# A fused decoder trunk on one core: the final norm taken by halves of a tile

### What does this kernel compute?

```python
def rms_norm(x, g):
    y = x * lax.rsqrt(jnp.mean(x * x, axis=-1, keepdims=True) + EPS)
    return y * g

x = x + merged @ w_out[i]                       # mixer
x = x + hierarchical_moe(rms_norm(x, norm_moe[i]), ...)
gate = jax.nn.sigmoid(rms_norm(x, norm_ple[i]) @ w_ple_gate[i])
x = x + gate * (p[i] @ w_ple_proj[i])
return rms_norm(x, norm_final)
```

### Which lines change?

The squares of the final norm are taken per half tile: x2's half n of tile i is squared as soon as it is complete, with the factor 1/D inside the square's scale, into x4_ms. VectorE adds the two half sums and EPS (final_mean), GpSimd makes the root. The product with the norm weight is split: GpSimd multiplies the left half of x2 by gB into xn3, without the root, and ScalarE then scales that half by the root in place; VectorE still does both factors in one instruction, for the right half alone. On VectorE the norm of tile i stands one tile later than before (behind the mean of tile i + 1). The store of a tile waits for both halves.

```diff
@@ -440,6 +440,7 @@
         pT_lo = at("pT_lo", [P, KP, S], RA + 20 * KB, F32R)
         sg = [at(f"sg{s}", [P, HALF], RA + 24 * KB + 2 * KB * s) for s in range(2)]
         junk2 = at("junk2", [P, D], RQ + 16 * KB)
+        x4_ms = at("x4_ms", [P, 4, T], RQ + 16 * KB + 2 * KB)
         xn3 = at("xn3", [P, T, D], RT + 1 * KB + 4 * KB)
         h3_hi = at("h3_hi", [P, KD, S], RO, F32R)
         h3_lo = at("h3_lo", [P, KD, S], RR, F32R)
@@ -552,6 +553,11 @@
         sg_ready = sem("sg_ready")
         x4_ready = sem("x4_ready")
         out_ready = sem("out_ready")
+        left_out_ready = sem("left_half_out_ready")
+        gained = sem("left_half_gained")
+        x4_squared = sem("x4_left_squared")
+        x4_mean = sem("x4_mean_ready")
+        x4_root = sem("x4_root_ready")
         out_done = sem("out_done")
         act_chain = sem("act_chain")
         dve_chain = sem("dve_chain")
@@ -734,6 +740,7 @@
                 load(C_TAIL + j, 0, src)
             rows_out(1, NE // 2 - 1)
             for i in range(T):
+                sp.wait_ge(left_out_ready, i + 1)
                 sp.wait_ge(out_ready, i + 1)
                 sp.dma_start(out[0, P * i:P * i + P, :], xn3[:, i, :]).then_inc(out_done, 16)
             sp.wait_ge(out_done, 16 * T)
@@ -861,8 +868,13 @@
                         .then_inc(yg_in[i], 16)
             for i in range(T):
                 root_of_ms(2, i)
+            pool.wait_ge(gB_in, 32)
             for i in range(T):
-                root_of_ms(3, i)
+                pool.wait_ge(x4_ready, i + 1)
+                pool.tensor_tensor(xn3[:, i, 0:HALF], x2[:, i, 0:HALF], gB[:, 0:HALF], ALU.mult).then_inc(gained, 1)
+            for i in range(T):
+                pool.wait_ge(x4_mean, i + 1)
+                pool.tensor_tensor(x4_ms[:, 3, i:i + 1], x4_ms[:, 2, i:i + 1], neghalf_col[:], ALU.pow).then_inc(x4_root, 1)
 
 
         @block.scalar
@@ -1161,6 +1173,21 @@
                 act.wait_ge(x3_ready, i + 1)
                 squares(2, i, x2[:, i, :], junk2)
             hi_part(C_TAIL + 4)
+
+            def half_of_square(j):
+                n, i = j // T, j % T
+                act.wait_ge(x4_ready, j + 1)
+                act.wait_ge(x4_squared, j)
+                act.activation(junk2[:, 0:HALF], x2[:, i, HALF * n:HALF * n + HALF], ACT.Square,
+                               scale=float(D) ** -0.5, accum_out=x4_ms[:, n, i:i + 1]).then_inc(x4_squared, 1)
+
+            def left_half_out(i):
+                act.wait_ge(gained, i + 1)
+                act.wait_ge(x4_root, i + 1)
+                act.activation(xn3[:, i, 0:HALF], xn3[:, i, 0:HALF], copy, scale=x4_ms[:, 3, i:i + 1])\
+                    .then_inc(left_out_ready, 1)
+
+            act.wait_ge(ss_done, 3 * T)
             for n in range(2):
                 for i in range(T):
                     j = T * n + i
@@ -1171,11 +1198,13 @@
                         act.wait_ge(x4_ready, j - 1)
 
                     act.activation(sg[j % 2][:], b[:], ACT.Sigmoid, scale=rstd[:, 2, i:i + 1]).then_inc(sg_ready, 1)
-                    if n == 1 and i > 0:
-                        act.wait_ge(x4_ready, T + i)
-                        squares(3, i - 1, x2[:, i - 1, :], junk2)
-            act.wait_ge(x4_ready, 2 * T)
-            squares(3, T - 1, x2[:, T - 1, :], junk2)
+                    if j > 0:
+                        half_of_square(j - 1)
+                    if n == 1 and i > 1:
+                        left_half_out(i - 2)
+            half_of_square(2 * T - 1)
+            left_half_out(T - 2)
+            left_half_out(T - 1)
 
 
         @block.vector
@@ -1600,11 +1629,15 @@
 
             dve.wait_ge(gB_in, 32)
 
+            def final_mean(i):
+                dve.wait_ge(x4_squared, T + i + 1)
+                dve.scalar_tensor_tensor(out=x4_ms[:, 2, i:i + 1], in0=x4_ms[:, 0, i:i + 1], scalar=EPS,
+                                         in1=x4_ms[:, 1, i:i + 1], op0=ALU.add, op1=ALU.add).then_inc(x4_mean, 1)
+
             def final_norm(i):
-                mean_sq(3, i)
-                dve.wait_ge(rstd_done, 3 * T + i + 1)
-                dve.scalar_tensor_tensor(out=xn3[:, i, :], in0=x2[:, i, :], scalar=rstd[:, 3, i:i + 1],
-                                         in1=gB[:], op0=ALU.mult, op1=ALU.mult).then_inc(out_ready, 1)
+                dve.wait_ge(x4_root, i + 1)
+                dve.scalar_tensor_tensor(out=xn3[:, i, HALF:], in0=x2[:, i, HALF:], scalar=x4_ms[:, 3, i:i + 1],
+                                         in1=gB[:, HALF:], op0=ALU.mult, op1=ALU.mult).then_inc(out_ready, 1)
 
             for n in range(2):
                 for i in range(T):
@@ -1618,7 +1651,11 @@
                         wait_full(dve, ("h3T", KD - 1))
                     dve.tensor_tensor(x2[:, i, cols], x2[:, i, cols], sg[j % 2][:], ALU.add).then_inc(x4_ready, 1)
                     if n == 1 and i > 0:
-                        final_norm(i - 1)
+                        final_mean(i - 1)
+                    if n == 1 and i > 1:
+                        final_norm(i - 2)
+            final_mean(T - 1)
+            final_norm(T - 2)
             final_norm(T - 1)
 
 
```

### What did one profiled run look like?

How to read it: one execution, slowest core, us unless ns; L and a number is a source line. 1 busy time by engine, 2 the same in 40 slices (tenths; PEclk the granted TensorE clock), 3 DMA queues, 4 the chain that set the end, 5 groups by cost and what they waited for, 6 DMA issues and landing times.

```text
span 764.5 us, 9665 instructions
## 1 busy us (share of the span) xinstructions
PE 714.8 (93%) x3423; PEld 599.2 (78%) x3423; DVE 531.8 (70%) x593; ACT 417.8 (55%) x454; POOL 93.9 (12%) x128
## 2 busy tenths in 40 slices
PE   3999999999999999999569999999999999978994
PEld 3888888888888888888458888888888888856783
DVE  4849486453365525844569999999999999966625
ACT  6482933452344342133237787777877778852713
POOL 2040411110011123000041100000000000004101
PEclk9999999999999999999669999999999999988998
DMA  8831314223122375243547999999999999787002
GB/s 241 272 112 56 111 56 143 92 97 110 56 82 97 125 270 169 96 181 141 190 133 307 379 408 408 415 408 418 418 416 414 417 410 415 319 307 266 5 1 110
DMA packets 57170, 173.33 MB, mean 227 GB/s; under 512 B 8080, under 2 KB 27056, under 8 KB 44720
## 3 DMA queue, kind: packets, MB, share of 16 engines
q1 hardware_dynamic: 47856, 146.67, 50.3%
q10 hardware_dynamic: 5824, 13.63, 4.8%
q0 software_dynamic: 3456, 12.58, 4.6%
HBM read 156.10 MB, written 16.78 MB: 226 GB/s over the span
## 4 chain that ended last, share of the span: by engine, by line
PE 82%; DVE 6%; DMA 4%; ACT 3%; issue 3%; POOL 1%; SPq 0%; POOLq 0%; DVEq 0%; ACTq 0%
PE bank L1629 25%; PE bank L1631 25%; PE bank L1630 25%; PE bank L1857 2%; DMA raw<-in_w_in_dram 1%; PE bank L1738 1%; PE bank L1891 1%; ACT whi L878 1%; PE bank L1726 1%; DVE wlo L1188 1%; DMA yg<-expert_out_scratch,slot_i 1%; PE bank L1782 1%; DMA h_scratch<-h 1%; PE bank L1728 1%; PE bank L1727 1%
## 5 line engine op out<-in xcount | busy, mean ns | idle before, releaser
L1188 DVE TENSOR_TENSOR wlo<-raw,whi 128x2048 fp32r<-128x2048 f32 x127 | 290.4, 2296 | 65.1 <-ACT whi L878 56.8
L878 ACT ACTIVATE whi<-raw 128x2048 fp32r<-128x2048 f32 x127 | 244.4, 1924 | 80.4 <-PE bank L1631 73.4
L1629 PE MATMUL bank<-hT_hi,whi 128*128 128x512 f32 x256 | 103.2, 403 | 4.1 <-DVE hT_lo L1212 4.1
L1629 PE MATMUL bank<-whi,XT_hi 128*128 128x512 f32 x256 | 103.9, 406 | 1.7 <-DVE XT_lo L1485 1.5
L1630 PE MATMUL bank<-hT_lo,whi 128*128 128x512 f32 x256 | 101.5, 396 | 0.0
L1631 PE MATMUL bank<-hT_hi,wlo 128*128 128x512 f32 x256 | 101.4, 396 | 0.0
L1631 PE MATMUL bank<-whi,XT_lo 128*128 128x512 f32 x256 | 101.0, 395 | 0.0
L1630 PE MATMUL bank<-wlo,XT_hi 128*128 128x512 f32 x256 | 100.9, 394 | 0.0
L1629 PEld LDWEIGHTS bank<-hT_hi,whi 128*128 128x128 f32 x256 | 49.3, 192 | 15.2 <-issue 4.5
L1629 PEld LDWEIGHTS bank<-whi,XT_hi 128*128 128x128 f32 x256 | 48.9, 191 | 11.5 <-DVE XT_lo L1485 1.9
L1631 PEld LDWEIGHTS bank<-hT_hi,wlo 128*128 128x128 f32 x256 | 49.1, 192 | 10.6
(11 more groups left out here) (261 smaller groups left out, 1245.0 us busy)
## 6 DMA issues: line engine op xcount, KB each, us to landing
raw<-in_w_exp_gate_dram SPq DMA_DIRECT2D x32, 1024.0 KB, 10.6
raw<-in_w_exp_up_dram SPq DMA_DIRECT2D x32, 1024.0 KB, 9.1
raw<-in_w_exp_down_dram SPq DMA_DIRECT2D x32, 1024.0 KB, 9.9
raw<-in_w_in_dram SPq DMA_DIRECT2D x18, 1024.0 KB, 5.3
expert_out_scratch<-Y SPq DMA_DIRECT2D x16, 512.0 KB, 5.9
gates_scratch<-stage ACTq DMA_DIRECT2D x16, 256.0 KB, 2.0
raw<-in_w_out_dram SPq DMA_DIRECT2D x4, 1024.0 KB, 5.1
raw<-in_w_ple_gate_dram SPq DMA_DIRECT2D x4, 1024.0 KB, 11.4
```

What stands on the lines that cost most here:

```text
L878: act.activation(whi[c % SPLIT_SLOTS][:], raw[raw_slot[c]][:], copy).then_inc(hi_ready, 1)
L1188: dve.tensor_tensor(wlo[c % SPLIT_SLOTS][:], raw[raw_slot[c]][:], whi[c % SPLIT_SLOTS][:].bitcast(F32), ALU.subtract).then_inc(lo_ready, 1)
L1629: pe.matmul(dst, lhs[0], rhs[0], start=first, stop=False)
```

### What were the times without the change?

| | us |
|---|---|
| median of three runs (lowest, highest) | 767.25 (766.26, 768.66) |
| the profiled execution's own time | 766.23 |
| its span in the profile | 764.5 |
| busy in the span: TensorE, VectorE, ScalarE, GpSimd | 714.8, 531.8, 417.8, 93.9 |

### What happened to the run time?

The kernel needs nearly the same time, 0.27% less.

Over 22 runs each, the changed kernel takes 764.18 us (median) and the kernel before 766.36 us; the ratio is 0.9973, with a 95% interval of 0.9963 to 0.9983, so 2.1 us less (1.3 to 2.8). The profiled execution after took 763.13 us, with a span of 761.4 us against 764.5 before.

The account below looks back on a forecast made before the run. Behind TensorE's last matmul only the tail counts, held back by VectorE's norms: 2.8 us gained by the last norm, 1.9 left after the stores, so 767.25 - 1.9 = 765.3 us, range 764.2 to 766.8.

Parts of the forecast that it names:

- The last product starts earlier: VectorE, last tile's product with pp: half norms, one tile later, let it start at 754.73 not 755.99, 1.26 us gained.
- The last norm is done 2.8 us earlier: VectorE's tail: after half square, mean, root and half norm, the last norm ends about 758.6 us instead of 761.41.
- The stores give part back: Final stores: tiles 1 to 3 queue at 1.3 us each, ending near 761.9 against 763.8; 1.9 us remain.
- GpSimd's products hide: GpSimd's left-half products, at most 2.3 us each, need only halves ready 10 us before, so they cost nothing.
- The half squares: Last tile's tail: half square estimated at 0.6 us, from 1.06 for a whole row, plus 0.2 to read the sum.
- The rival: ScalarE's copies between sigmoids need table loads, 1.28 us each; two mean about 0.7 us loss, 768.0 us; held unlikely.

### Why was the prediction right?

**The main cause.** Before, VectorE took each tile's final norm in one instruction of 1.28 us over 1024 columns, and that stood in the last tile's way three times: ahead of its product with pp (the projected p), which started 1.97 us after its sigmoid began; ahead of its mean; and as its own norm. For the mean, these rows of the kernel before show it:

```profile
758.12 1.28 DVE L1606 SCALAR_TENSOR_TENSOR xn<-x,rstd,gB 128x1024 f32<-128x1024 f32 x1 [0.66 <-POOL rstd L749]
759.32 0.15 DVE L1193 TENSOR_SCALAR ms<-ss 128x1 f32<-128x1 f32 x1
```

The last tile's square was done at 758.58, but its mean (759.32) stood behind the norm of the tile ahead. The change leaves VectorE 512 columns of 0.75 us each and gives the rest to GpSimd and ScalarE. With this split alone, the squares taken whole and each norm at its old place, the span ended 8.49 us after the start of the last sigmoid; before it was 10.48, with the whole change 8.61 (each from one profile and good to 0.05 us). The measured gain over 22 runs is 2.1 us (1.3 to 2.8), and the trace shows 1.87 us of it in the tail; the forecast gain was 1.9. The forecast time, 765.3 us, lies 1.1 above the measured 764.18, and 0.9 of that is where it started: the median of three runs of the kernel before was 767.25, that of 22 is 766.36.

**The last product starts earlier: right in size, half right in cause.** Forecast was a start 0.71 us after the sigmoid's; measured 0.72. It was put down to the shorter norm together with its place in VectorE's stream, one tile later. The shorter norm alone already brings it to 0.90, the later place alone to 0.72.

**The last norm is done 2.8 us earlier: right, 2.66 measured.** The forecast led from the last half square over the mean and the root of the last tile to its norm. These steps took what was forecast: that root ended 3.80 us after the last sigmoid's start where 3.83 was forecast, and a half norm of 0.75 behind it would have been done at 4.58, as forecast. (The sum puts the square's end at 757.03, where its terms, 756.14 + 0.6 + 0.2, give 756.94, and names no cause for the rest.) The missing 0.15 us, up to the measured 4.73, come from a chain that the forecast left out, as it priced every root at 0.55 us on GpSimd. With the norms at the later place, the root of tile 2 starts behind a half norm of VectorE, takes 0.99 us and ends at 756.07; the norm of tile 2 starts only then (756.11) and the last one right behind it.

**The stores give part back: right, 0.9 forecast, 0.79 measured.** With three tiles ready within 1.9 us, 1.5 MB move without a gap at 369 to 423 GB/s, and the last store needs 3.4 us to land instead of 2.6. With the stores of tiles 1 and 2 left out, the same kernel ended 0.76 us earlier, which shows the queue to be the cause. By the Trainium skill, "SBUF — State Buffer", section "SBUF: two separate sides", the 16 DMA engines together move at most some 436 GB/s; the trace, with at most 423 GB/s in a slice after the change and 437 before, agrees to 0.3%.

**GpSimd's products hide: right for the end, though they weren't free.** Forecast at 2.3 us each at most, they took 1.29 to 1.61 us in the first column half, and three instructions of VectorE beside them 1.52 to 1.66 us instead of 0.69. The banks come 2.7 us apart there, and the last sigmoid did not wait for any of it.

**The half squares: no gain wherever they were tried.** The forecast charged the half square 0.6 + 0.2 us where a whole one costs 1.05 + 0.2, as if that were part of the gain. Half squares alone ended at 10.57 us against 10.48; added to the new order 9.44 against 9.45; added to the split 8.40 against 8.49. In each of these the last mean stood behind a norm in VectorE's stream, and the square was done before. Whole squares with both the split and the new order, the combination that the forecast adds up, were not run. There the trace of the change shows the last mean waiting for the half square (it starts at 755.72, the sum is read out at 755.69), so whether the whole change would end later with whole squares is not shown.

**The new order: a gain alone, none with the rest.** Norms one tile later are worth 1.03 us alone, but with split and half squares the end came 0.21 us later with them than without (8.61 against 8.40, one profile each). They save 0.2 us at the last product, lengthen the roots, and push tile 1's store back to where it stands in a row with the next two.

**The rival did not come.** It was that ScalarE's scaled copies of the left halves would call for another table, 1.28 us a load. No table load stood between the sigmoids and these copies.

**What stays open.** The last sigmoid started anywhere from 752.40 to 757.06 us in eight profiles, with nothing changed on TensorE's path. The two outer ones differ in TensorE's granted clock in the stretch from 340 to 400 us (0.83 and 0.74 of full speed, 0.77 in the profile before and 0.80 after), which goes with the direction of the times; between them the order is not strict, as two kernels at 0.80 and 0.77 had it at 753.53 and 753.55. Why that clock differs from one execution to the next was not tried. This scatter is why whole times could not rank the parts, and why the two spans differ by 3.1 us and not by 1.9.

### What carries over to other kernels?

At the end of a kernel, look for what stands in the in-order stream ahead of the last tile's steps, and shorten that one instruction: here handing half of a 1.28 us norm to idle engines ended the kernel as early as all three edits did (8.49 against 8.61 us). Two edits that each take time off the same wait don't add: the later place of the norms gave 1.03 us alone and the split 1.99, and both with half squares 1.87. When the last tiles finish closer together, their stores queue: here the last 512 KB waited some 0.76 us, so the kernel with the last norm done at 5.32 us and its stores apart ended at 8.40, sooner than the one with the last norm done at 4.73, which ended at 8.61.

### What did the runs show of the hardware?

VectorE and GpSimd can hold each other up when both read SBUF. A root of 128x1 on GpSimd takes 0.55 us alone; where it started 0.16 to 0.17 us behind the start of a VectorE norm with two SBUF inputs it ended 0.41 us after that norm's end, whether the norm was a half one (root 0.99 us) or a whole one (1.52 us). The other way round, a VectorE add of 0.69 us, started 0.5 us into a GpSimd product, ended 0.55 us after that product did. A cost that follows the partner's end and not one's own length looks like a lock, not like shared bandwidth. The Trainium skill says so in "SBUF — State Buffer", section "SBUF: two separate sides": the port pair that the two share is an exclusive lock, held for the whole instruction by whoever starts first, also for a VectorE instruction with two SBUF inputs against a GpSimd one that reads SBUF. The trace agrees with it in these cases, with the numbers above.

It does not in one other. In the changed kernel the last root started first and a half norm 0.07 us behind it (its timeline, 756.05 to 756.2 us):

```profile
756.04 0.55 POOL L877 TENSOR_TENSOR x_ms<-x_ms,neghalf_col 128x1 f32<-128x1 f32 x1
756.11 0.75 DVE L1639 SCALAR_TENSOR_TENSOR xn<-x,x_ms,gB 128x512 f32<-128x512 f32 x1 [0.23 <-POOL x_ms L877]
```

The two ran beside each other for 0.48 us, and each took only the time that it takes alone. With a whole norm in the half one's place, in the kernel with only the order changed, it was the same: 0.54 us for the root, 1.28 for the norm. So a root of 128x1 that starts first holds up no norm behind it; why is not shown.
